# The silu gate projections of two branches moved beside a bisection search, with a new order of logarithm and exponential in the attentions

**Profile.** How to read it: one execution, slowest core, us unless ns; L and a number is a source line. 1 busy time by engine, 2 the same in 40 slices (tenths; PEclk the granted TensorE clock), 3 DMA queues, 4 the chain that set the end, 5 groups by cost and what they waited for, 6 DMA issues and landing times.

```text
span 1484.6 us, 23380 instructions; the slowest of 8 cores (1466.9 to 1484.6 us)
## 1 busy us (share of the span) xinstructions
PE 1148.0 (77%) x6637; PEld 506.8 (34%) x6637; DVE 822.3 (55%) x1327; ACT 949.6 (64%) x1459; POOL 386.0 (26%) x787
## 2 busy tenths in 40 slices
PE   2778875464389688889567767888886999999996
PEld 1432332121245222236233333333432344444432
DVE  4658889998766667756654422111325355445422
ACT  4538868999546789976468889999578223233200
POOL 2332224556546300013434540000004032223100
PEclk9979998668579699999779989999999999999999
DMA  8311110001210100002320040000004123324168
GB/s 228 100 30 33 42 26 18 0 1 29 58 29 15 33 1 1 1 16 47 100 71 1 1 114 1 1 1 1 1 17 112 29 75 87 94 65 112 59 189 244
DMA packets 118444, 77.36 MB, mean 52 GB/s; under 512 B 16560, under 2 KB 107824, under 8 KB 118320
## 3 DMA queue, kind: packets, MB, share of 16 engines
q1 hardware_dynamic: 113712, 67.47, 17.5%
q10 hardware_dynamic: 4608, 8.39, 1.5%
HBM read 67.42 MB, written 8.39 MB: 51 GB/s over the span
## 4 chain that ended last, share of the span: by engine, by line
PE 52%; ACT 15%; issue 14%; DVE 9%; DMA 5%; POOL 3%; SPq 1%; ACTq 1%; DVEq 0%; POOLq 0%
PE bank L304 33%; PE bank L911 6%; ACT sb_pT L844 5%; DMA sb_xres<-x 4%; PE bank L925 3%; PE bank L934 2%; PE bank L1102 2%; PE bank L1088 2%; DVE sb_scr L1139 2%; PE bank L936 1%; ACT sb_scr L1186 1%; DVE sb_bhss L1516 1%; SPq L343 1%; DMA sb_first<-w_in 1%; ACT sb_rec L858 1%
## 5 line engine op out<-in xcount | busy, mean ns | idle before, releaser
L844 ACT ACTIVATE sb_pT<-bank 128x1024 bf16<-128x1024 f32 (+1 forms) x336 | 283.2, 904 | 31.7 <-PE bank L911 19.5
L304 PE MATMUL bank<-sb_wb,sb_hT 128*128 128x512 bf16 (+3 forms) x1024 | 213.1, 369 | 45.9 <-ACT sb_qiT L777 25.4
L304 PE MATMUL bank<-sb_hT,sb_wg 128*128 128x512 bf16 x768 | 183.6, 382 | 3.5 <-DVEq L76 3.5
L1242 DVE TENSOR_SCALAR_CACHE_REDUCE sb_scr<-sb_irow,sb_bmid 128x384 bf16<-128x384 f32 (+2 forms) x144 | 155.0, 1142 | 7.7 <-POOL sb_bmid L1193 6.2
L1803 ACT ACTIVATE sb_sg<-bank 128x512 f32<-128x512 f32 x96 | 57.2, 596 | 156.2 <-PE bank L304 150.8
L259 POOL TENSOR_TENSOR sb_wg<-sb_stg,sb_gk 128x1024 bf16<-128x1024 f32 x24 | 48.1, 2016 | 384.4 <-DMA sb_stg<-w_in 247.0
L304 PEld LDWEIGHTS bank<-sb_wb,sb_hT 128*128 128x128 bf16 x1024 | 97.7, 106 | 147.0 <-issue 79.6
L304 PE MATMUL bank<-sb_hT,sb_wb 128*128 128x512 bf16 x384 | 106.3, 439 | 53.9 <-ACT sb_yT L775 40.9
L1186 ACT ACTIVATE sb_scr<-sb_irow,sb_bmid 128x2048 bf16<-128x2048 f32 (+4 forms) x80 | 142.1, 1792 | 2.7 <-POOL sb_bmid L1193 2.6
L866 DVE TENSOR_TENSOR sb_pT<-sb_pT,sb_maskT 128x1024 bf16<-128x1024 bf16 (+3 forms) x160 | 97.5, 630 | 39.8 <-ACT sb_pT L844 39.1
L911 PE MATMUL bank<-sb_qbT,sb_kbT 96*128 96x512 bf16 (+3 forms) x320 | 89.7, 362 | 35.1 <-ACT sb_pT L844 33.4
(11 more groups left out here) (239 smaller groups left out, 1928.2 us busy)
## 6 DMA issues: line engine op xcount, KB each, us to landing
sb_stg<-w_in SPq DMA_DIRECT2D x57, 512.0 KB, 4.2
sb_xin<-x SPq DMA_DIRECT2D x16, 512.0 KB, 9.1
sb_xres<-x SPq DMA_DIRECT2D x32, 256.0 KB, 5.6
out<-sb_oo ACTq DMA_DIRECT2D x32, 256.0 KB, 5.9
sb_stg<-w_br SPq DMA_DIRECT2D x24, 256.0 KB, 3.2
sb_stg<-w_mem SPq DMA_DIRECT2D x8, 512.0 KB, 3.9
sb_stg<-w_out SPq DMA_DIRECT2D x8, 512.0 KB, 4.6
sb_first<-w_in SPq DMA_DIRECT2D x4, 512.0 KB, 10.0
```

The source lines that it names most:

```text
L304: inst = pe.matmul(ps_ap, lhsT=lhs_of(kc), rhs=rhs_of(kc), start=(kc == 0), stop=(kc == kch - 1))
L844: act.activation(out=pT[n % NP][:, :, lo:hi], in_=pairs[n % 2][:, :, lo:hi], func=AF.Exp, scale=float(scale)).then_inc(at_p.s, 1)
L1242: dve.tensor_scalar(out=jv[i % 2][:, 0:(i + 1) * 128], in0=row(i), scalar1=mid[:, c:c + 1], scalar2=0.0, op0=ALU.is_ge, op1=ALU.add, accum ...
```

**Timings so far.**

- time, median of 3 runs: 1486.35 us (1478.28 to 1534.68)
- the profiled execution: 1485.8 us, span 1484.6 us
- spans of the 8 cores: 1466.9 to 1484.6 us
- TensorE matmuls busy: 1148.0 us, 77%
- ScalarE busy: 949.6 us, 64%
- VectorE busy: 822.3 us, 55%
- GpSimd busy: 386.0 us, 26%
- HBM read, written: 67.42 MB, 8.39 MB

**Computes.**

```python
h = rms_norm(x, g_norm)
(q_a, k_a, v_a, q_i, k_i, w_i, z_a, c_q, c_kv, k_rope, z_b, q_m, z_m, gate_logits) = split(h @ w_in)
o_a = dsa_attention(...)      # each row attends to its 256 best keys, scored by the indexer q_i, k_i, w_i
o_b = causal_attention(...)   # latent attention, from c_q, c_kv, k_rope
o_m = softmax(q_m @ k_m.T * 128**-0.5) @ v_m   # 4 heads into 256 memory tokens
ys = stack([o_a * silu(z_a), o_b * silu(z_b), o_m * silu(z_m)])
merged = sum over branches of sigmoid(gate_logits) * (ys @ w_branch)
out = x + merged @ w_out
```

**Change tried.**

1. silu(z_b) and silu(z_m) are computed in the search stage, behind the values of A and silu(z_a). Their results go through a ring of four tiles (in kiT) to two tensors in HBM, and are fetched into yT[1] beside the queries of B and into yT[2] beside attention B. The two other `plain_stage` parts are gone, and the loads of weights are placed anew.
2. `plain_stage` yields its position after every unit, where it did after every second one.
3. The split of tiles in the search: ScalarE counts tiles 15, 14, 13, 12, 8 (67 blocks of 128 columns) where it counted 15, 12, 14, 13, 11 (70 blocks); VectorE counts 66 blocks where it counted 63, in a new order.
4. Index keys and queries are woven later against the rows.
5. In the attentions, the logarithm of a finished block's denominators stands ahead of a step's exponential, the inverse behind it.
6. In the queries of B, 9 of 16 evacuations stay on ScalarE, where all 16 were; the queries of M use three PSUM pairs, where they used two.

```diff
-        def plain_stage(items):
+        def plain_stage(items, ring4=None):
...
             def pe_plain():
                 for n, (it, u, first, last) in enumerate(units):
...
-                    yield (n + 1) // 2 * 2 / (len(units) + 1)
+                    yield (n + 1) / (len(units) + 1)
...
             def act_plain():
...
+                    else:
+                        m = spills.index(n)
+                        if m >= 4:
+                            act.wait_ge(vg_spill[m % 4].s, 16 * (m // 4))
+                        act.activation(out=ring4[m % 4], in_=pairs[3][:, n % 2, :], func=AF.Silu).then_inc(vg_out.s, 1)
+                    yield (n + 1) / (len(units) + 1)
+
+            def sp_plain():
+                for m, n in enumerate(spills):
+                    it, u, _, _ = units[n]
+                    b, t = u // 4, u % 4
+                    yield (n + 1) / (len(units) + 1)
+                    sp.wait_ge(vg_out.s, b1 + n + 1)
+                    sp.dma_start(out=it[2][:, b, t * 512:(t + 1) * 512], in_=ring4[m % 4]).then_inc(vg_spill[m % 4].s, 16)
...
+        def fetch_stage(k, src, dst):
+            def sp_fetch():
+                sp.dma_start(out=dst, in_=src).then_inc(z_ld[k].s, 16)
+                yield 0.5
+                sp.wait_ge(z_ld[k].s, 16)
+            return {"sp": sp_fetch()}, lambda: None
...
             def act_attention():
                 for n in range(N + LAG + 1):
-                    if n < N:
...
-                        act.activation(out=pT[n % NP][:, :, lo:hi], in_=pairs[n % 2][:, :, lo:hi], func=AF.Exp, scale=float(scale)).then_inc(at_p.s, 1)
...
                             n1 = ac_inc(act.activation(out=rec[k % 2][:], in_=po[:, 1, :], func=AF.Ln))
+                    if n < N:
...
+                        act.activation(out=pT[n % NP][:, :, lo:hi], in_=pairs[n % 2][:, :, lo:hi], func=AF.Exp, scale=float(scale)).then_inc(at_p.s, 1)
+                    if k is not None:
                         act.wait_ge(ac.s, n1)
                         act.activation(out=rec[k % 2][:], in_=rec[k % 2][:], func=AF.Exp, scale=-1.0).then_inc(at_r.s, 1)
...
-                    part(first_weights_stage(pk), 0.05, 0.25), part(index_keys_stage(pk, CI, SI, kiT, wall[:], wabs, wsgn, eyes, sgn_x, sgn_y), 0.23, 0.98),
-                    part(index_queries_stage(pk, CI, SI, wabs, qiT), 0.25, 1.0))
+                    part(first_weights_stage(pk), 0.05, 0.25), part(index_keys_stage(pk, CI, SI, kiT, wall[:], wabs, wsgn, eyes, sgn_x, sgn_y), 0.38, 1.13),
+                    part(index_queries_stage(pk, CI, SI, wabs, qiT), 0.40, 1.15))
...
-            AGRP = [(15, 12), (14, 13, 11)]
+            VGRP = [2, 11, 3, 6, 4, 10, 5, 9, 7]
+            VCOL = [(0, 5), (5, 9)]
+            VBIG = (11, 6, 10, 9)
+            AGRP = [(15, 14), (13, 12, 8)]
...
             run(part(({"act": act_search(), "pool": pool_search(), "dve": dve_search()}, nothing)),
-                part(plain_stage([("values", "va", hT, NT, lambda i: vau[:, i, :, :]), ("silu", "za", yT[0])])),
-                part(load_stage(["ka"]), 0.7, 1.0))
+                part(plain_stage([("values", "va", hT, NT, lambda i: vau[:, i, :, :]), ("silu", "za", yT[0]), ("spill", "zb", zb_d), ("spill", "zm", zm_d)],
+                                 [kiT[:, 0, k * 512:(k + 1) * 512] for k in range(4)])),
+                part(load_stage(["zb"]), 0.30, 0.42), part(load_stage(["zm"]), 0.55, 0.67), part(load_stage(["ka"]), 0.8, 0.92))
...
-            n_act = 10 if keys else 16
+            n_act = 10 if keys else 9
...
                     run(part(latent_heads_stage(ps_, cqT, wuq, 3, False, qbT, GC_QB, (CQB, SQB), None, None, None)),
-                        part(plain_stage([("silu", "zb", yT[1])])))
+                        part(fetch_stage(0, zb_d[:, :, :], yT[1][:])))
...
-                run(part(heads_stage(ps_, [("qm", None, qmT, GC_QM)], [pairs[0], pairs[1]], hT, 4, 128, 0)),
-                    part(plain_stage([("silu", "zm", yT[2])])))
+                run(part(heads_stage(ps_, [("qm", None, qmT, GC_QM)], [pairs[0], pairs[1], pairs[3]], hT, 4, 128, 0)))
```

More of the change, by code:

```diff
@@ L51, in build_program @@
     out_d = dram("out", [S, D], F32, kind="ExternalOutput")
+    zb_d = dram("zb", [128, 4, S], BF16, kind="Internal")
+    zm_d = dram("zm", [128, 4, S], BF16, kind="Internal")
     pe, act, dve, pool, sp = nc.tensor, nc.scalar, nc.vector, nc.gpsimd, nc.sync
@@ L212, in build_program @@
         W = {"ki": (win_d, C_KI, 72, GK_NORM, 0), "qi": (win_d, C_QI, 512, GK_NORM, 1), "va": (win_d, C_VA, 512, GK_NORM, 0),
[L213 to L216, removed]
+             "za": (win_d, C_ZA, 512, GK_NORM, 1), "zb": (win_d, C_ZB, 512, GK_NORM, 0), "zm": (win_d, C_ZM, 512, GK_NORM, 1),
+             "ka": (win_d, C_KA, 512, GK_NORM, 0), "qa": (win_d, C_QA, 512, GK_NORM, 1), "cq": (win_d, C_CQ, 384, GK_NORM, 0),
+             "ckv": (win_d, C_CKV, 288, GK_NORM, 1), "km": (wmem_d, 0, 512, GK_MEM, 1), "vm": (wmem_d, 512, 512, GK_MEM, 1),
+             "qm": (win_d, C_QM, 512, GK_NORM, 0)}
         W_USE = {}
@@ L746, in build_program @@
         vg_out = sig("vg_out")
-        def plain_stage(items):
+        vg_spill = [sig("vg_spill%d" % k) for k in range(4)]
+        def plain_stage(items, ring4=None):
             units = []
             for it in items:
-                units += [(it, u, u == 0, u + 1 == (16 if it[0] == "silu" else it[3])) for u in range(16 if it[0] == "silu" else it[3])]
+                count = it[3] if it[0] == "values" else 16
+                units += [(it, u, u == 0, u + 1 == count) for u in range(count)]
+            spills = [n for n in range(len(units)) if units[n][0][0] == "spill"]
             b0, b1 = vg_mm.b, vg_out.b
@@ L760, in pe_plain @@
                         pe.wait_ge(vg_out.s, b1 + n - 1)
-                    if it[0] == "silu":
+                    if it[0] == "values":
+                        pe_mm(pairs[3][:, n % 2, :], lambda kc: it[2][:, kc, u * 128:(u + 1) * 128], lambda kc: w[:, kc, 0:512], 8).then_inc(vg_mm.s, 1)
+                    else:
                         b, t = u // 4, u % 4
                         pe_mm(pairs[3][:, n % 2, :], lambda kc: w[:, kc, b * 128:(b + 1) * 128], lambda kc: hT[:, kc, t * 512:(t + 1) * 512], 8).then_inc(vg_mm.s, 1)
-                    else:
-                        pe_mm(pairs[3][:, n % 2, :], lambda kc: it[2][:, kc, u * 128:(u + 1) * 128], lambda kc: w[:, kc, 0:512], 8).then_inc(vg_mm.s, 1)
@@ L766, in pe_plain @@
                     if last:
                         pe_weight_done(it[1])
-                    yield (n + 1) // 2 * 2 / (len(units) + 1)
+                    yield (n + 1) / (len(units) + 1)
             def act_plain():
                 for n, (it, u, first, last) in enumerate(units):
+                    b, t = u // 4, u % 4
                     act.wait_ge(vg_mm.s, b0 + n + 1)
-                    if it[0] == "silu":
-                        b, t = u // 4, u % 4
+                    if it[0] == "values":
+                        act.activation(out=it[4](u), in_=pairs[3][:, n % 2, :], func=AF.Copy).then_inc(vg_out.s, 1)
+                    elif it[0] == "silu":
@@ L775, in act_plain @@
                         act.activation(out=it[2][:, b, t * 512:(t + 1) * 512], in_=pairs[3][:, n % 2, :], func=AF.Silu).then_inc(vg_out.s, 1)
                     else:
-                        act.activation(out=it[4](u), in_=pairs[3][:, n % 2, :], func=AF.Copy).then_inc(vg_out.s, 1)
-                    yield (n + 1) // 2 * 2 / (len(units) + 1)
+                        m = spills.index(n)
+                        if m >= 4:
+                            act.wait_ge(vg_spill[m % 4].s, 16 * (m // 4))
@@ new lines, in act_plain @@
+                        act.activation(out=ring4[m % 4], in_=pairs[3][:, n % 2, :], func=AF.Silu).then_inc(vg_out.s, 1)
[3 more added lines that the diff above has]
+                    it, u, _, _ = units[n]
+                    b, t = u // 4, u % 4
+                    yield (n + 1) / (len(units) + 1)
+                    sp.wait_ge(vg_out.s, b1 + n + 1)
+                    sp.dma_start(out=it[2][:, b, t * 512:(t + 1) * 512], in_=ring4[m % 4]).then_inc(vg_spill[m % 4].s, 16)
+                if spills:
+                    for k in range(4):
+                        sp.wait_ge(vg_spill[k].s, 16 * (len(spills) // 4))
@@ L782, in leave @@
                 vg_out.b += len(units)
-            return {"pe": pe_plain(), "act": act_plain()}, leave
+            return {"pe": pe_plain(), "act": act_plain(), "sp": sp_plain()}, leave
+        z_ld = [sig("z_ld0"), sig("z_ld1")]
+        def fetch_stage(k, src, dst):
[4 more added lines that the diff above has]
+            return {"sp": sp_fetch()}, lambda: None
         at_s = sig("at_s")
@@ L838, in act_attention @@
                 for n in range(N + LAG + 1):
-                    if n < N:
[L840 to L843, removed]
```

(39 more changed lines are left out.)

**Forecast.** Queries of B were taken as bound by a ScalarE, VectorE and GpSimd chain once table loads go, queries of M by TensorE, with the search paying. 1486 - 62 + 52 = 1476 us, range 1450 to 1505.

**Effect.** Run time went up by 1.0%.

The kernel after takes 1497.89 us (median of four runs, 1494.75 to 1500.02). Its ratio to the kernel before is 1.0103, with a 95% interval of 1.0062 to 1.0143: it is slower by about 1%. In a later session before took 1483.88 us (median of seven).

What follows compares the result with a forecast made beforehand.

Steps and rivals of the forecast that it cites:

- Queries of B: Stage of the queries of B: without table loads, 16 silu passes and seven evacuations, 76 us falls to 50, a gain of 26.
- Queries of M: Stage of the queries of M, bound by TensorE for 61.65 of 66 us: half its long matmuls go, a gain of 28.
- Rows ahead of the index: Stage of rows, index keys and queries: putting rows ahead of the index may give 4 us.
- New order in the attentions: In the attentions, the new order of logarithm and exponential may give 4 us.
- The search: Search stage: load doubles to 64 units in clumps, a round takes 12.1 to 14.3 us; 52 us more taken.
- the units ahead of the first round and behind the last: In the search, outside its 15 rounds: more units there cost about 10 us.
- The strongest way to the other side: Clock stays low in the search's clumps: search grows by 84 us, kernel takes 1508; a slower kernel had chance 0.08.

**Why the kernel was slower where a small gain was forecast.**

The main cause: **in the search, ScalarE waits for TensorE in the middle of each clump of evacuations.** The search runs in 16 rounds, in each of which ScalarE counts five tiles. Beside it TensorE makes projection results (units of 8 matmuls), and ScalarE reads each out of its PSUM bank (an evacuation). The order in which the two kinds of work are woven puts the 64 units, which were 32, in clumps of three or four between rounds. Only two PSUM banks are in use, and the third result is started when the first has been read out. This took a round from 9.88 to 14.5 us and the search from 172.9 to 252.2. ScalarE's idle time ahead of the evacuations grew from 9 to 75 us. With nothing but the counts spread between the evacuations the search took 197.2 us and the kernel 1441.96, 3.0% below before; with nothing but four banks in place of two it took 196.7 us and 1438.84. Either repair removes 55 of the 79 us by which the search had grown, so the moved work and its traffic, with what waiting is left, cost about 24.

Point by point:

- **Queries of B, forecast 26 us less, from 76 to 50:** 25.2 us less. ScalarE's busy time fell from 63.2 to 30.8 us, and the 15 table loads of 1.28 us are gone. But the stage went from 80.3 to 55.1 us: both ends of the forecast are about 5 us short, the first because the stretch had been read from 781 us on and the stage began at 776.3, so that the difference came out this near in part by luck. How much of it the table loads, the silu passes and the moved evacuations gave each was not tried.
- **Queries of M, forecast 28 us less:** right, 28.2. Half the long matmuls left a stage that TensorE bounded; TensorE's busy time fell from 61.7 to 34.4 us. The 13 table loads of this stage (16.7 us of ScalarE), of which the forecast said nothing, went too.
- **Rows ahead of the index, forecast 4 us less:** 5.2 us less in that stage. It was not tried alone.
- **New order in the attentions, forecast 4 us less:** mis-sized. The three attentions gained 10.7 us, and putting the old order back cost 10.8. The forecast gave no working for the 4. In attention M the idle time of ScalarE ahead of exponentials, inverses and logarithms is 9.8 us with the old order and 7.3 with the new; in A and B the gain was not taken apart.
- **The search, forecast as 52 us more, measured 79:** the mechanism (a third unit that waits for the first evacuation) was right, the size was not, and this is the step that failed and turned the sign. The forecast gave a round 12.1 us with the full clock and 14.3 with the half one (8.5 of counts and a clump of 3.6 or 5.8) and took a value between, 42 us more over 15 rounds, "as the longer bursts should raise the clock". Measured were 14.5 us; the counts took their 8.5. The two units that TensorE makes ahead are done early in the counts; it then stands still for 4.8 to 6.4 us, and the granted clock is 0.50 to 0.61 just when the third unit runs, though it averages 0.71 to 0.78 over the search, by core. A mean grant says little about the grant at the one place where someone waits. When 16 matmuls whose result nobody reads were put into that pause, the clock stayed at 1.00 in 5 to 9 of 16 clumps; the wait there was 1.65 us instead of 3.3, and the search fell to 235.8 us. Such clumps took 3.3 us with three units and 5.05 with four, so an estimate from these rows for the full clock in every clump is a round of 12.6 us and 41 us more over 15 rounds (eight clumps of three, seven of four). The 42 us of the forecast were thus the price at the full clock, though meant as a value between; the 27 or so on top are, by this estimate, the low clock. The rest of the search, forecast 10 us more for the units ahead of the first round and behind the last, took 9.5.

With 69 us more in the rounds instead of about 42, and the attentions better by 7, the forecast of 10 us less becomes 9 to 10 more, which the stages show. The time measured, 1497.89 us, lies between the bounds named, 1450 and 1505, but on the other side of the kernel before. The strongest way to the other side that had been named, a clock that stays low in the clumps, is what came: it was forecast as 84 us more in the search, and was 79. (The forecast's own terms for the half clock add up to 67 and 10, which is 77; where the 84 came from it did not say.)

The Trainium skill, "TensorE: Matmul & The Clock Gate", section "HAM oscillation — how this bites in real kernels", tells of a matmul kernel in which pauses between bursts of matmuls bring the clock down again each time. The traces agree: a grant of 0.50 to 0.61 behind pauses of 4.8 to 6.4 us in 15 of 16 clumps of the kernel after. With the 16 matmuls in it and 1.8 to 3.0 us of pause left, the grant was 1.00 in 5 to 9 of 16; what decided in the others, behind pauses of the same length, stays open.

**What to carry to other kernels.**

Count how many results a producer can have ready, and compare it with how many the consumer takes in one go. If the consumer takes more, the surplus runs at the producer's latency. More buffers or a finer interleaving can cure it: here either gave 55 us, for one yield between counts or for two more banks. Doubling work in a shared stage can double the clump too (from two to three or four here), not just the busy time; the price is in the wait, so ask of the timeline what stands ready at the moment of demand.

Price TensorE's work at the clock of the moment when someone waits for it. Here it had paused for 4.8 to 6.4 us just ahead of that moment, and a third unit cost ScalarE 3.3 us of waiting in place of 1.65, under a mean grant of 0.71 to 0.78 for the stage. Where such a pause stands ahead of the demand, forecast with the half clock.

**What was not expected of the hardware.**

In the profiled execution of the kernel after, the records show a third grant, 0.81, beside 0.50 and 1.00. It was there on parts of the search (cores 0 to 3, 6 and 7) and, on cores 6 and 7, through nearly the whole of the stage of keys and queries of A. The busy time of that stretch, core 6 and then core 4 of the same die (each by its own time):

```profile
501.00:575.00 74.00, 71.07 (x355) 33.79 (x359) 38.77 (x46) 40.16 (x63) 37.85 (x62) 0.81 0.03 9
```

```profile
501.00:560.00 59.00, 56.31 (x342) 28.45 (x340) 37.14 (x46) 38.29 (x60) 37.20 (x62) 1.00 0.04 10
```

That stage took 86.3 and 85.2 us on cores 6 and 7 and 72.0 to 74.0 on the other six, so 12 us of the slowest core's 1496.2 are its. It isn't the cause of the longer search: cores 4 and 5, without it there, took 252.2 and 250.0 us, the other six 251.8 to 254.3, and the same kernel with only the old order of logarithm and exponential in the attentions had the same clumps, no 0.81 on any core, and a search of 251.8 us. It can be part of the 5 to 6 us between the measured times and the stages' +9: that variant took 1503.36 us, and without the 10.8 us of its old order it would be at about 1493, an estimate, which is 9 us above before. The same page of the Trainium skill, section "Seeing it yourself", names a current limit that takes a whole die to 13/16 of the clock, which is 0.81, once three of its cores run dense matmuls. The figure agrees; that it takes the whole die does not show here, as core 4 had 1.00 in the same stage. Why it came in this execution and in none of the profiled ones of the four experiments and of before stays open.
